# Where the 16-bit weight copies of a two-layer encoder are made, and from which queue they are loaded

## The chip, the cores and the metric

The kernel runs on all 8 cores of one Trainium2 chip, as one program launched once. The metric is device time in microseconds (us) of the slowest core; lower is better. No core talks to another: each works on its own 6,144 output rows, and they share only the chip's memory system.

## The reference

Two request batches go through the same two layers. Everything is computed from f32 inputs; the kernel keeps the operands of its matrix products in 16 bits.

```python
def encoder_layer(x, w_in, pool_w, pool_scale, conv_w, w_out, w_gate, w_up, w_down, g1, g2, g3, g4):
    u = rmsnorm(x, g1) @ w_in                 # (S,1024) @ (1024,6144): pool, B, C, V, gate a, gate b
    pool, B, C, V, ga, gb = split(u, 6)
    y_a = pool_scale * concat(centred_mean_minus_self(pool_g, w) @ pool_w[g]   # w = 2, 4, 8, 16
                              for g in range(4))
    y_b = B * dwconv3_centred(C * V)
    m = sigmoid(ga) * y_a + sigmoid(gb) * y_b
    x = x + rmsnorm(m @ w_out, g2)            # (1024,1024)
    f = rmsnorm(x, g3)
    hid = silu(f @ w_gate) * (f @ w_up)       # (1024,2816) each
    return x + rmsnorm(hid @ w_down, g4)      # (2816,1024)
```

## The kernel before

Each layer's rows are cut into 9 tiles of at most 768 rows (18 in all, tile 9 opening layer two), and every tile streams the layer's whole weights as 62 units of at most 128 x 2048 elements through eight slots: 24 for `w_in`, 4 for `w_out`, 22 for gate and up, 12 for `w_down`. A unit's load waits until TensorE has used the unit eight places earlier; GpSimd issues all loads. In the first tile of a layer (`FIRST_TILES`) a unit comes from the f32 inputs in a casting transfer, and ScalarE's queue stores the 16-bit copy from its slot to `w16`; the eight later tiles load that copy. The pool branch's weights are first multiplied with `pool_w` on TensorE ("fold", four products a layer, all eight during tile 0, through buffers inside `hid`). The order on TensorE is: `in` of tile n, first half of `down` of tile n-1 (`d0`), `out` of n, second half of `down` (`d1`), gate and up of n. GpSimd's program is in order, so a load also waits for the arithmetic ahead of it, and after `out` and `d1` it computes all row factors before it issues the loads.

Of the kernel before, what the change touches and what calls it, by code (L numbers as in the profile page):

```python
# [72 lines left out]
FIRST_TILES = (0, N // 2)  # L73
# [6 lines left out]
def unit_place(kind, i):  # L80
    return {"in": 0, "out": 24, "gu": 28, "d0": 50, "d1": 56}[kind] + i
# [40 lines left out]
def build_once(seen):  # L122
# [13 lines left out]
    w16 = nc.dram_tensor("w16", [DEPTH, 62, 128, 2048], BF16).ap()  # L136
    folded = nc.dram_tensor("folded", [DEPTH, KC, 128, 1024], F16).ap()
# [23 lines left out]
    names = ["pe_done", "act_done", "dve_done", "pool_done", "consts"]  # L161
    names += [f"slot_loaded{i}" for i in range(NS)] + [f"{k}{i}" for k in ("fold_loaded", "fold_stored") for i in range(2)]
    names += [f"slot_stored{i}" for i in range(NS)]
# [9 lines left out]
    with contextlib.ExitStack() as es:  # L173
# [27 lines left out]
        pe_done, act_done, dve_done, pool_done, consts = (sig[n] for n in names[:5])  # L201
        gains_loaded = [sig[f"gains_loaded{i}"] for i in range(4)]
        slot_stored = [sig[f"slot_stored{i}"] for i in range(NS)]
        slot_loaded = [sig[f"slot_loaded{i}"] for i in range(NS)]
# [3 lines left out]
        xr_loaded, om_stored = ([sig[f"{k}{b}"] for b in range(3)] for k in ("xr_loaded", "om_stored"))  # L208

# [17 lines left out]
        fold_in = [hid[:, 4 * i:4 * i + 4, :].rearrange("p a b -> p (a b)").bitcast(F16) for i in range(2)]  # L227
        fold_out = [hid[:, 8 + 4 * i:12 + 4 * i, :].rearrange("p a b -> p (a b)").bitcast(F16)[:, 0:2048] for i in range(2)]

        fold_wp = [hid[:, 16 + i, :].bitcast(F16)[:, 0:512] for i in range(2)]  # L230

        def tensor_program(e):
# [13 lines left out]
            def unit(kind, n, i):  # L246
                u = unit_no[(kind, n, i)]
                e.wait_ge(slot_loaded[u % NS].sem, slot_loaded[u % NS].at(u))
                return u % NS
# [14 lines left out]
            def fold(q):  # L264

                e.wait_ge(fold_loaded[q % 2].sem, fold_loaded[q % 2].at(q))
                for hf in range(2):
                    p = open_pair(("fold", q, hf))
                    for i4 in range(4):
                        for uc in range(2):  # L270
                            k = hf * 4 + i4
                            i = e.matmul(p[:, i4 * 256:i4 * 256 + 256],
                                         lhsT=fold_in[q % 2][:, uc * 1024 + k * 128:uc * 1024 + k * 128 + 128],
                                         rhs=fold_wp[q % 2][:, uc * 256:uc * 256 + 256],
                                         start=(uc == 0), stop=(uc == 1))
                    i.then_inc(pe_done.sem, pe_done.tick(("fold", q, hf)))
# [25 lines left out]
            for n in range(N + 1):  # L302
                if n < N:
                    t = TILES[n]
                    for b in range(len(blocks(t.w))):
                        e.wait_ge(h_turned[b].sem, h_turned[b].at(n))
                    for c in range(KC):
                        for i, names2 in enumerate((("V", "C"), ("gb", "B"), ("u", "ga"))):
                            s = unit("in", n, 3 * c + i)
                            for a in range(2):  # L310
                                project((names2[a], n, c), slot16(s)[:, a * 1024:a * 1024 + 1024], h_t, t.w)
                            used("in", n, 3 * c + i)
                        if n == 0 and c + 2 < 8:
                            fold(c + 2)
                for half in range(2):
# [31 lines left out]
        def scalar_program(e):  # L347
# [12 lines left out]
            def norm1_squares(n, b):  # L360
                nr = blocks(TILES[n].w)[b][1]
                e.wait_ge(xs_loaded[b].sem, xs_loaded[b].at(n))
                if n > 0:
                    e.wait_ge(pool_done.sem, pool_done.at(("r", 0, n - 1, b)))
                square_sum(xs[b % 2][0:nr, :], nr, 0, b, ("ss", 0, n, b))
# [8 lines left out]
            def fold_copy(q):  # L374
                for hf in range(2):
                    e.wait_ge(pe_done.sem, pe_done.at(("fold", q, hf)))
                    if q >= 2:
                        e.wait_ge(fold_stored[q % 2].sem, fold_stored[q % 2].at(q - 2))
                    e.activation(out=fold_out[q % 2][:, hf * 1024:hf * 1024 + 1024], in_=pair_of(("fold", q, hf))[:, :],
                                 func=AF.Copy).then_inc(act_done.sem, act_done.tick(("read", ("fold", q, hf))))  # L380

            def keep_weights(kind, n, i):

                if n in FIRST_TILES:
# [3 lines left out]
                    nel = unit_size(kind, i)  # L388
                    e.dma_start(out=w16[TILES[n].layer, unit_place(kind, i)][:, 0:nel], in_=slots[s][:, 0:nel]).then_inc(
                        slot_stored[s].sem, slot_stored[s].tick(u, 16))  # L390

            for b in range(len(blocks(TILES[0].w))):
                norm1_squares(0, b)
                if b % 2 == 1 and b < 4:
                    fold_copy(b // 2)
            for n in range(N + 1):
                if n < N:
                    t = TILES[n]
                    for c in range(KC):
# [15 lines left out]
                        if n == 0 and c + 2 < 8:  # L415
                            fold_copy(c + 2)
                if n > 0:
                    for i in range(6):
                        keep_weights("d0", n - 1, i)
                    for b, (a, nr) in enumerate(blocks(TILES[n - 1].fw)):  # L420
# [13 lines left out]
                if n > 0:  # L434
                    for i in range(6):
                        keep_weights("d1", n - 1, i)
                    for b, (a, nr) in enumerate(blocks(TILES[n - 1].fw)):
# [3 lines left out]
                if n < N:  # L441
                    t = TILES[n]
                    for j in range(JC):
# [5 lines left out]
                        keep_weights("gu", n, j)  # L449
                        if n + 1 < N and j % 3 == 1 and j // 3 < len(blocks(TILES[n + 1].w)):  # L450
                            norm1_squares(n + 1, j // 3)

        def vector_program(e):
# [22 lines left out]
            def norm1(n, b):  # L476
# [5 lines left out]
                scaled_by_r(0, xs[b % 2][0:nr, :], nr, b, g_pre[0], ("h", n, b))  # L482
# [22 lines left out]
            for n in range(N + 1):  # L505
# [53 lines left out]
                if n > 0:  # L559
                    for b, (a, nr) in enumerate(blocks(TILES[n - 1].fw)):  # L560
# [37 lines left out]
                if n < N:  # L598
                    t = TILES[n]
                    if n == 0:  # L600
                        for b in range(2):
                            e.wait_ge(fold_stored[b].sem, fold_stored[b].at(6 + b))
# [11 lines left out]
        def gpsimd_program(e):  # L614
# [6 lines left out]
            def load(u):  # L621
# [5 lines left out]
                s = u % NS  # L627
                if u >= NS:
                    e.wait_ge(pe_done.sem, pe_done.at(("used", u - NS)))
                    if units[u - NS][1] in FIRST_TILES:  # L630
                        e.wait_ge(slot_stored[s].sem, slot_stored[s].at(u - NS))
                nel = unit_size(kind, i)
                if n not in FIRST_TILES:
                    e.dma_start(out=slots[s][:, 0:nel], in_=w16[l, unit_place(kind, i)][:, 0:nel]).then_inc(  # L634
                        slot_loaded[s].sem, slot_loaded[s].tick(u, 16))
                elif kind == "in" and i % 3 == 2:
                    q = l * 4 + i // 6
                    e.wait_ge(fold_stored[q % 2].sem, fold_stored[q % 2].at(q))
                    e.dma_start(out=slot16(s)[:, 0:1024], in_=folded[l, i // 3]).then_inc(
# [10 lines left out]
                else:  # L650
                    e.dma_start(out=slots[s][:, 0:nel], in_=w_d[l, int(kind[1]), i][:, 0:nel]).then_inc(
                        slot_loaded[s].sem, slot_loaded[s].tick(u, 16))

# [47 lines left out]
            def load_fold(q):  # L701
                if q >= 2:
                    e.wait_ge(pe_done.sem, pe_done.at(("fold", q - 2, 1)))
                e.dma_start(out=fold_in[q % 2][:, 0:2048], in_=w_pt[q // 4, q % 4]).then_inc(
                    fold_loaded[q % 2].sem, fold_loaded[q % 2].tick(("first", q), 16))
                e.dma_start(out=fold_wp[q % 2], in_=w_pw[q // 4, q % 4]).then_inc(
                    fold_loaded[q % 2].sem, fold_loaded[q % 2].tick(q, 16))

            load_fold(0)
            load_gain(0, 0)  # L710
            load_fold(1)
            load(0)
            e.wait_ge(dve_done.sem, dve_done.at("mhalf"))
            for b, (a, nr) in enumerate(blocks(TILES[0].w)):
                norm1_rstd(0, b)
                if b == 1:
                    load(1)
                    load(2)
                if b == 3:
                    load(3)  # L720
            for u in range(4, NS):
# [7 lines left out]
            for n in range(N + 1):  # L729
                if n < N:  # L730
                    t = TILES[n]
                    f0 = col0(t)
                    for c in range(KC):
                        for i in range(3):
                            after("in", n, 3 * c + i)
                        if n == 0 and c + 4 < 8:
                            load_fold(c + 4)
# [16 lines left out]
                if n < N:  # L754
                    bl = blocks(TILES[n].fw)
                    for b, (a, nr) in enumerate(bl):
                        rstd(1, n, b, nr, 4 * EPS)
# [3 lines left out]
                    for i in range(4):  # L761
                        after("out", n, i)
# [4 lines left out]
                if n > 0:  # L767
                    for b, (a, nr) in enumerate(blocks(TILES[n - 1].fw)):
                        rstd(3, n - 1, b, nr, EPS)
                    for i in range(6):  # L770
                        after("d1", n - 1, i)
# [3 lines left out]
                if n < N:  # L775
                    if n == N // 2 - 1:
                        load_gain(1, 0)
                    for j in range(JC):
                        after("gu", n, j)
                        if n + 1 < N and j % 3 == 1 and j // 3 < len(blocks(TILES[n + 1].w)):  # L780
                            norm1_rstd(n + 1, j // 3)

        def sync_program(e):
            def load_xs(n, b):
# [5 lines left out]
                if b >= 2:  # L790
# [4 lines left out]
                e.dma_start(out=xs[b % 2][0:nr, :], in_=layer_in[t.layer][t.in_row + a:t.in_row + a + nr, :]).then_inc(  # L795
# [11 lines left out]
            def load_xr(key):  # L807
# [4 lines left out]
                if k >= 3:  # L812
# [21 lines left out]
            def store_fold(q):  # L834
                e.wait_ge(act_done.sem, act_done.at(("read", ("fold", q, 1))))
                for c2 in range(2):
                    e.dma_start(out=folded[q // 4, 2 * (q % 4) + c2].rearrange("p (k h) -> p k h", k=KC),
                                in_=fold_out[q % 2].rearrange("p (k h) -> p k h", k=KC)[:, :, c2 * 128:c2 * 128 + 128]).then_inc(
# [3 lines left out]
            load_xs(0, 0)  # L842
            load_xs(0, 1)
            for b in range(nb0):
                turn(("h", 0, b), h_turned, h_t)
                if b + 2 < nb0:
                    load_xs(0, b + 2)
                if b % 2 == 1 and b < 4:
                    store_fold(b // 2)
            for n in range(N + 1):  # L850
# [3 lines left out]
                if n == 0:  # L854
                    for q in range(2, 8):
                        store_fold(q)
                if n < N:
# [152 lines left out]
```

## Time and profile before

| what | value |
|---|---|
| time, median of 3 runs (lowest to highest) | 5667.23 us (5607.25 to 6393.64) |
| the profiled execution, its own time | 5587.75 us |
| its span | 5586.2 us |
| TensorE matmul busy | 5206.2 us (93%) |
| VectorE, GpSimd, ScalarE busy | 2388.2, 1368.1, 1216.0 us |
| TensorE's granted clock, by core | 0.971 to 0.976 of full speed |
| moved by DMA | 961.28 MB, 172 GB/s on average |
| chain that ended last | TensorE 81%, DMA 10%, GpSimd 3%, VectorE 2% |

The profile is one execution on the slowest core. Busy time is a share of the whole span; what a stretch is bound by is read from that stretch's own idle time on TensorE and from what ended it. The table of stretches below gives for each engine its busy time and instructions, then the clock granted to TensorE (1.00 is full speed), the mean busy share of the 16 DMA engines (slightly over 1 where packets overlap) and the bytes moved a second.

### The profile page before, as it was taken

The page shows a single profiled execution, that of the slowest core. Times are in us where ns is not written, and L with a number is a line of the kernel's source. Part 1 is how long each engine was busy: PE and PEld are TensorE (multiplying, and loading weights), DVE is VectorE, ACT ScalarE, POOL GpSimd, SP SyncE. Part 2 cuts the span into 40 slices and gives each one's busy share as a digit, 9 for nine tenths or more (in the row PEclk, how much of TensorE's full clock was granted, in tenths as well). Part 3 has the DMA queues.
Part 4 walks back from the last instruction along what each step waited for, and adds up shares of the span by engine and source line. Part 5 has one row for each costly group of instructions (what it writes and reads, how often), then busy time and mean ns, then how long its engine had stood idle before and what let it go on. Part 6 is the DMA issues. An engine that isn't in the chain of part 4 may idle for free.

```text
span 5586.2 us, 86859 instructions; the slowest of 8 cores (5506.4 to 5586.2 us)
## 1 busy us (share of the span) xinstructions
PE 5206.2 (93%) x32444; PEld 3188.6 (57%) x32444; DVE 2388.2 (43%) x2715; ACT 1216.0 (22%) x1971; POOL 1368.1 (24%) x2465
## 2 busy tenths in 40 slices
PE   5579899989999999999998899999999999999999
PEld 3345465756465656556564545666655656564655
DVE  3315344444535353535453352535354535344442
ACT  2111222222222222221212121222222122222221
POOL 2212222221312222222332121222222222222131
PEclk9789999999999999999999899999999999999999
DMA  9994846464554646373789866373737374746453
GB/s 202 203 195 128 220 137 192 153 191 144 160 169 147 199 146 201 119 207 109 219 214 224 182 161 202 123 229 123 226 97 213 132 208 137 208 131 194 132 177 129
DMA packets 475596, 961.28 MB, mean 172 GB/s; under 512 B 248528, under 2 KB 249584, under 8 KB 475184
## 3 DMA queue, kind: packets, MB, share of 16 engines
q0 software_dynamic: 167584, 584.33, 36.4%
q1 hardware_dynamic: 289744, 307.42, 21.0%
q10 hardware_dynamic: 17856, 63.97, 3.4%
q8 instruction: 266, 4.36, 0.3%
q14 instruction: 146, 1.20, 0.1%
HBM read 801.97 MB, written 169.08 MB: 174 GB/s over the span
## 4 chain that ended last, share of the span: by engine, by line
PE 81%; DMA 10%; POOL 3%; DVE 2%; issue 2%; ACT 1%; SPq 0%; another core or an unknown queue 0%; ACTq 0%; DVEq 0%; POOLq 0%
PE pair L260 64%; PE pair L290 12%; PE pair L331 4%; DMA slot<-w 4%; DMA w<-slot 2%; DMA xs<-x 1%; POOL rst L667 1%; POOL ssq L665 1%; DVE om L461 1%; ACT junk L357 1%; DMA xs<-xin 1%; DVE ht L461 1%; DMA slot<-w_d 1%; DMA h_t<-ht 1%; DVE om L464 0%
## 5 line engine op out<-in xcount | busy, mean ns | idle before, releaser
L260 PE MATMUL pair<-h_t,slot 128*128 128x384 f16 (+4 forms) x13824 | 2027.9, 310 | 63.1 <-DMA h_t<-ht 51.6
L260 PE MATMUL pair<-f_t,slot 128*128 128x320 f16 (+2 forms) x12672 | 1868.0, 311 | 129.2 <-ACT tmp L447 52.5
L260 PEld LDWEIGHTS pair<-h_t,slot 128*128 128x128 f16 x13824 | 1355.4, 98 | 732.0 <-issue 66.9
L260 PEld LDWEIGHTS pair<-f_t,slot 128*128 128x128 f16 x12672 | 1245.3, 98 | 751.7 <-issue 140.8
L634 POOL DMA_DIRECT2D slot<-w x992 | 537.3, 543 | 2676.0 <-PE pair L260 2222.3
L290 PE MATMUL pair<-slot,hid 128*128 128x512 bf16 x4268 | 964.1, 387 | 131.9 <-DMA slot<-w 86.3
L464 DVE TENSOR_TENSOR hid<-pair,tmp 128x640 bf16<-128x640 f32 (+2 forms) x396 | 343.3, 870 | 1340.4 <-PE pair L260 1247.8
L290 PEld LDWEIGHTS pair<-slot,hid 128*128 128x128 bf16 x4268 | 421.2, 99 | 666.8 <-issue 194.8
L447 ACT ACTIVATE tmp<-pair 128x640 f32<-128x640 f32 (+2 forms) x396 | 292.9, 741 | 1441.2 <-PE pair L260 1287.4
L411 ACT ACTIVATE mix<-pair 128x768 f32<-128x768 f32 (+4 forms) x288 | 214.5, 745 | 774.6 <-PE pair L260 774.6
L461 DVE SCALAR_TENSOR_TENSOR om<-pair,rst,g_post 128x1024 f32<-128x1024 f32 (+1 forms) x194 | 196.8, 1014 | 433.2 <-POOL rst L667 428.4
L331 PE MATMUL pair<-slot,m_t 128*128 128x512 bf16 (+1 forms) x1552 | 340.9, 381 | 19.7 <-POOL hist L744 19.7
L461 DVE SCALAR_TENSOR_TENSOR mix<-mix,pair 128x768 f32<-128x768 f32 (+4 forms) x144 | 125.4, 871 | 541.9 <-PE pair L260 541.9
L741 POOL TENSOR_TENSOR m_t<-tmp 128x640 bf16<-128x640 f32 (+2 forms) x144 | 234.8, 1631 | 390.1 <-DVE tmp L461 389.8
L461 DVE SCALAR_TENSOR_TENSOR tmp<-mix,cs,tmp 128x640 f32<-128x640 f32 (+2 forms) x288 | 269.7, 936 | 33.0 <-DVE tmp L527 0.5
L357 ACT ACTIVATE junk<-pair 128x1024 bf16<-128x1024 f32 (+1 forms) x194 | 157.3, 811 | 579.5 <-PE pair L290 390.2
L667 POOL TENSOR_TENSOR rst<-ssq,mhalf 128x1 f32<-128x1 f32 (+1 forms) x394 | 263.5, 669 | 59.6 <-POOL ssq L665 2.1
L331 PEld LDWEIGHTS pair<-slot,m_t 128*128 128x128 bf16 (+1 forms) x1552 | 152.3, 98 | 205.5 <-issue 24.8
L464 DVE TENSOR_TENSOR om<-om,xr 128x1024 f32<-128x1024 f32 x194 | 237.8, 1226 | 40.7 <-DVE om L461 32.9
L541 DVE TENSOR_TENSOR_SCAN tmp<-mix,first_sum 128x640 f32<-128x640 f32 (+2 forms) x144 | 237.8, 1651 | 15.3 <-DVE first_sum L538 0.5
L409 ACT ACTIVATE mix<-pair,cs 128x768 f32<-128x768 f32 (+4 forms) x144 | 120.4, 836 | 565.5 <-PE pair L260 565.5
L665 POOL TENSOR_SCALAR ssq<-ssq 128x1 f32<-128x1 f32 (+1 forms) x394 | 143.5, 364 | 334.4 <-ACT junk L357 309.8
(45 smaller groups left out, 1760.9 us busy)
## 6 DMA issues: line engine op xcount, KB each, us to landing
slot<-w POOLq DMA_DIRECT2D x960, 512.0 KB, 4.2
w<-slot ACTq DMA_DIRECT2D x120, 512.0 KB, 10.5
xmid<-om SPq DMA_DIRECT2D x96, 512.0 KB, 3.0
xr<-xmid SPq DMA_DIRECT2D x96, 512.0 KB, 7.3
xr<-xin SPq DMA_DIRECT2D x48, 512.0 KB, 8.1
x<-om SPq DMA_DIRECT2D x48, 512.0 KB, 5.9
xr<-x SPq DMA_DIRECT2D x48, 512.0 KB, 6.6
yout<-om SPq DMA_DIRECT2D x48, 512.0 KB, 5.0
```

What stands on the lines that cost most here:

```text
L260: i = e.matmul(p[:, a * 512:a * 512 + hw], lhsT=w[:, k * 128:k * 128 + 128], rhs=rhs[:, k, a * hw:a * hw + hw], start=(k == 0), stop=(k == ...
L290: i = e.matmul(ps[b // 2][0:nr, (b % 2) * 512:(b % 2) * 512 + 512], lhsT=hid[:, j, a:a + nr], rhs=slots[s][:, (j % 4) * 512:(j % 4) * 512 ...
L331: i = e.matmul(p[0:nr, hf * 512:hf * 512 + 512], lhsT=m_t[:, k, a:a + nr], rhs=slots[s][:, (k % 2) * 1024 + hf * 512:(k % 2) * 1024 + hf * ...
L357: e.activation(out=junk[0:nr, 0:src.shape[-1]], in_=src, func=AF.Square, accum_out=ssq[0:nr, kind, b:b + 1]).then_inc(act_done.sem, act_do ...
L411: i = e.activation(out=dst, in_=src, func=AF.Tanh, scale=0.5)
L447: e.activation(out=flat(tmp[j % 4][:, 0:t.fw], t.fw), in_=halves(pair_of(("g", n, j)), t.fw), func=AF.Silu).then_inc(act_done.sem, act_don ...
L461: return e.scalar_tensor_tensor(out=out, in0=in0, scalar=scalar, in1=in1, op0=op0, op1=op1)
L464: return e.tensor_tensor(out=out, in0=in0, in1=in1, op=op)
L541: step(e.tensor_tensor_scan(out=ws, data0=buf[:, U, f0 + half - 1:f0 + half - 1 + fw], data1=buf[:, U, f0 - half - 1:f0 - half - 1 + fw], ...
L634: e.dma_start(out=slots[s][:, 0:nel], in_=w16[l, unit_place(kind, i)][:, 0:nel]).then_inc(slot_loaded[s].sem, slot_loaded[s].tick(u, 16))
L667: step(e.tensor_tensor(out=rst[0:nr, kind, b:b + 1], in0=a, in1=mhalf[0:nr, :], op=ALU.pow), event or ("r", kind, n, b))
L741: step(e.tensor_tensor(out=m_t[:, c, 0:t.fw], in0=tmp[2 * (c % 2)][:, 0:t.fw], in1=tmp[2 * (c % 2) + 1][:, 0:t.fw], op=ALU.add), ("m", n, c))
```

## The change

- In layer one, a unit is loaded from the f32 inputs, cast on the way, in every tile up to a tile of its own (`keep_tile`, 1 to 4), and stored from its slot only in that tile; later tiles load the copy. Tile 0 stores nothing.
- For layer two, all 62 units are cast from memory to memory by GpSimd's queue during gate and up of tiles 4 to 7 (`convert`); tile 9 and all after it load the copies.
- Loads of 16-bit copies are issued by ScalarE (`load16`), those of f32 weights still by GpSimd (`load`).
- Layer two's four folds move from tile 0 to tiles 2 to 5, with buffers in `o0`.
- In tile 0 the x blocks go to six buffers of their own (`xs`, `xr`, `om`), loaded at once; the first loads are in another order.
- After `out` and `d1`, slot loads are issued before the last block's row factor, no longer behind all of them.

```diff
-FIRST_TILES = (0, N // 2)
+CONVERT_FROM = 4
+FOLD_TILES = (2, 3, 4, 5)
+def keep_tile(kind, i):
+    return (1, 2, 2, 3, 3, 4)[(unit_place(kind, i) + (0 if kind in ("in", "gu") else 46)) % 6]
...
+        def x_buf(n, b):
+            return xs[b % 2] if n > 0 else (xs + xr + om)[b]
...
+            def load16(was):
+                u = unit_no[was] + NS
+                if u >= len(units):
+                    return
+                kind, n, i = units[u]
+                l = TILES[n].layer
+                s = u % NS
+                if l == 1 or n > keep_tile(kind, i):
+                    e.wait_ge(pe_done.sem, pe_done.at(("used", u - NS)))
+                    if TILES[was[1]].layer == 0 and was[1] == keep_tile(was[0], was[2]):
+                        e.wait_ge(slot_stored[s].sem, slot_stored[s].at(u - NS))
...
+                    e.dma_start(out=in_slot(s, kind, unit_size(kind, i)), in_=kept(l, kind, i)).then_inc(
+                        slot_loaded16[s].sem, slot_loaded16[s].tick(u, 16))
             def keep_weights(kind, n, i):
-                if n in FIRST_TILES:
+                if TILES[n].layer == 0 and n == keep_tile(kind, i):
...
                         for i in range(3):
                             keep_weights("in", n, 3 * c + i)
+                        for i in range(3):
+                            load16(("in", n, 3 * c + i))
...
                         e.wait_ge(pe_done.sem, pe_done.at(("out", n, b)))
+                        if b == len(bl) - 1:
+                            for i in range(4):
+                                load16(("out", n, i))
...
                         keep_weights("gu", n, j)
+                        if j > 0:
+                            load16(("gu", n, j - 1))
...
             def load(u):
+                if l == 1 or n > keep_tile(kind, i):
+                    return
...
-                if n not in FIRST_TILES:
-                    e.dma_start(out=slots[s][:, 0:nel], in_=w16[l, unit_place(kind, i)][:, 0:nel]).then_inc(
-                        slot_loaded[s].sem, slot_loaded[s].tick(u, 16))
...
+            def convert(k):
+                if k < 62:
+                    kind, i = converted_units()[k]
...
+                        e.dma_start(out=kept(1, kind, i), in_=src[:, 0:nel]).then_inc(converted.sem, converted.tick("all", 16))
...
                     for b, (a, nr) in enumerate(bl):
+                        if b == len(bl) - 1:
+                            for i in range(4):
+                                after("out", n, i)
                         rstd(1, n, b, nr, 4 * EPS)
                         if b >= 1:
                             rstd(2, n, b - 1, bl[b - 1][1], EPS)
                     rstd(2, n, len(bl) - 1, bl[-1][1], EPS)
-                    for i in range(4):
-                        after("out", n, i)
...
                     for j in range(JC):
                         after("gu", n, j)
+                        if CONVERT_FROM <= n < N // 2 - 1 and j % 11 != 10:
+                            convert((n - CONVERT_FROM) * 20 + j - j // 11)
...
-            load_xs(0, 0)
-            load_xs(0, 1)
+            for b in range(nb0):
+                load_xs(0, b)
```

## Rows read from the trace of the kernel before

**Rows 1.** Busy time by stretch, slowest core; columns as told above.

```profile
core 6: us, PE busy (x) PEld busy (x) DVE busy (x) ACT busy (x) POOL busy (x), PEclk, DMA share, GB/s
0.00:100.00 100.00, 45.90 (x298) 31.55 (x299) 26.52 (x30) 22.56 (x30) 26.72 (x51) 1.00 0.95 187
...
200.00:300.00 100.00, 49.78 (x286) 28.87 (x285) 32.27 (x31) 18.48 (x31) 22.13 (x41) 0.74 0.80 190
300.00:400.00 100.00, 73.90 (x520) 51.59 (x518) 19.06 (x22) 15.32 (x24) 12.46 (x26) 0.88 1.13 191
...
1000.00:2700.00 1700.00, 1646.46 (x10242) 1004.12 (x10240) 762.67 (x870) 382.39 (x618) 421.64 (x760) 0.99 0.53 162
...
3000.00:3100.00 100.00, 77.35 (x495) 50.49 (x494) 29.09 (x34) 17.60 (x33) 20.85 (x40) 0.89 1.03 220
3100.00:3200.00 100.00, 81.01 (x508) 51.30 (x507) 29.98 (x35) 14.55 (x20) 16.41 (x29) 0.87 0.87 188
```

**Rows 2.** TensorE's waits, whole span: us in total, times, longest us.

```profile
PE pair L290 <- DMA slot<-w: 86.3, 15, 10.2
```

**Rows 3.** DMA queues from 0 to 450 us: packets, MB, share of 16 engines.

```profile
q10 hardware_dynamic: 7200, 26.22, 16.9%
```

More of the change, by code:

```diff
@@ L80, in unit_place, with converted_units @@
 def unit_place(kind, i):
-    return {"in": 0, "out": 24, "gu": 28, "d0": 50, "d1": 56}[kind] + i
+    return {"in": 0, "gu": 24, "out": 0, "d0": 4, "d1": 10}[kind] + i
+def keep_tile(kind, i):
+    return (1, 2, 2, 3, 3, 4)[(unit_place(kind, i) + (0 if kind in ("in", "gu") else 46)) % 6]
+def converted_units():
+    return ([("in", i) for i in range(24)] + [("out", i) for i in range(4)] + [("gu", j) for j in range(JC)]
+            + [(f"d{half}", i) for half in range(2) for i in range(6)])
 def all_units():
@@ L135, in build_once @@
     xmid = nc.dram_tensor("xmid", [DEPTH, ROWS_OUT[0], D], F32).ap()
-    w16 = nc.dram_tensor("w16", [DEPTH, 62, 128, 2048], BF16).ap()
-    folded = nc.dram_tensor("folded", [DEPTH, KC, 128, 1024], F16).ap()
+    w_f16 = nc.dram_tensor("w_f16", [DEPTH, 46, 128, 2048], F16).ap()
+    w_bf16 = nc.dram_tensor("w_bf16", [DEPTH, 16, 128, 2048], BF16).ap()
     layer_in, layer_out = (xin, x1), (x1, yout)
@@ L159, in build_once @@
     xr_no = {x: i for i, x in enumerate(xr_order)}
-    names = ["pe_done", "act_done", "dve_done", "pool_done", "consts"]
+    names = ["pe_done", "act_done", "dve_done", "pool_done", "consts", "converted"]
     names += [f"slot_loaded{i}" for i in range(NS)] + [f"{k}{i}" for k in ("fold_loaded", "fold_stored") for i in range(2)]
-    names += [f"slot_stored{i}" for i in range(NS)]
+    names += [f"{k}{i}" for k in ("slot_stored", "slot_loaded16_") for i in range(NS)]
     names += [f"{k}{b}" for k in ("xs_loaded", "h_turned", "f_turned") for b in range(NBMAX)]
@@ L200, in build_once @@
             sig[n].sem = es.enter_context(nc.semaphore(n))
-        pe_done, act_done, dve_done, pool_done, consts = (sig[n] for n in names[:5])
+        pe_done, act_done, dve_done, pool_done, consts, converted = (sig[n] for n in names[:6])
         gains_loaded = [sig[f"gains_loaded{i}"] for i in range(4)]
         slot_stored = [sig[f"slot_stored{i}"] for i in range(NS)]
+        slot_loaded16 = [sig[f"slot_loaded16_{i}"] for i in range(NS)]
         slot_loaded = [sig[f"slot_loaded{i}"] for i in range(NS)]
@@ L208, in build_once, with kept, in_slot @@
         xr_loaded, om_stored = ([sig[f"{k}{b}"] for b in range(3)] for k in ("xr_loaded", "om_stored"))
+        def kept(l, kind, i, nel=None):
+            nel = nel or unit_size(kind, i)
+            return (w_f16 if kind in ("in", "gu") else w_bf16)[l, unit_place(kind, i)][:, 0:nel]
+        def in_slot(s, kind, nel):
+            return (slot16(s) if kind in ("in", "gu") else slots[s])[:, 0:nel]
         def slot16(i):
@@ L225, in col0, with scratch @@
             return HB + t.in_off
-        fold_in = [hid[:, 4 * i:4 * i + 4, :].rearrange("p a b -> p (a b)").bitcast(F16) for i in range(2)]
-        fold_out = [hid[:, 8 + 4 * i:12 + 4 * i, :].rearrange("p a b -> p (a b)").bitcast(F16)[:, 0:2048] for i in range(2)]
-        fold_wp = [hid[:, 16 + i, :].bitcast(F16)[:, 0:512] for i in range(2)]
+        def x_buf(n, b):
+            return xs[b % 2] if n > 0 else (xs + xr + om)[b]
+        def scratch(q):
+            if q < 4:
+                both = hid[:, 8 * (q % 2):8 * (q % 2) + 8, :].rearrange("p a b -> p (a b)")
+            else:
+                both = o0[:, :, :].rearrange("p a b -> p (a b)").bitcast(BF16)
+            both = both.bitcast(F16)
+            return both[:, 0:2048], both[:, 2048:2560], both[:, 2560:4608]
         def tensor_program(e):
@@ L247, in unit @@
                 u = unit_no[(kind, n, i)]
-                e.wait_ge(slot_loaded[u % NS].sem, slot_loaded[u % NS].at(u))
+                if n > keep_tile(kind, i):
+                    e.wait_ge(slot_loaded16[u % NS].sem, slot_loaded16[u % NS].at(u))
+                else:
+                    e.wait_ge(slot_loaded[u % NS].sem, slot_loaded[u % NS].at(u))
                 return u % NS
@@ L312, in tensor_program @@
                             used("in", n, 3 * c + i)
-                        if n == 0 and c + 2 < 8:
+                        if n == 0 and c < 2:
                             fold(c + 2)
+                        if n in FOLD_TILES and c == 3:
+                            fold(4 + n - FOLD_TILES[0])
                 for half in range(2):
@@ L378, in fold_copy @@
                         e.wait_ge(fold_stored[q % 2].sem, fold_stored[q % 2].at(q - 2))
-                    e.activation(out=fold_out[q % 2][:, hf * 1024:hf * 1024 + 1024], in_=pair_of(("fold", q, hf))[:, :],
+                    e.activation(out=scratch(q)[2][:, hf * 1024:hf * 1024 + 1024], in_=pair_of(("fold", q, hf))[:, :],
                                  func=AF.Copy).then_inc(act_done.sem, act_done.tick(("read", ("fold", q, hf))))
+            def load16(was):
[9 more added lines that the diff above has]
+                        e.wait_ge(slot_stored[s].sem, slot_stored[s].at(u - NS))
+                    if (kind, n, i) == ("in", N // 2, 0):
+                        e.wait_ge(converted.sem, converted.at("all"))
+                        for b in range(2):
+                            e.wait_ge(fold_stored[b].sem, fold_stored[b].at(6 + b))
+                    e.dma_start(out=in_slot(s, kind, unit_size(kind, i)), in_=kept(l, kind, i)).then_inc(
+                        slot_loaded16[s].sem, slot_loaded16[s].tick(u, 16))
             def keep_weights(kind, n, i):
-                if n in FIRST_TILES:
+                if TILES[n].layer == 0 and n == keep_tile(kind, i):
                     u = unit_no[(kind, n, i)]
@@ L387, in keep_weights @@
                     e.wait_ge(slot_loaded[s].sem, slot_loaded[s].at(u))
-                    nel = unit_size(kind, i)
-                    e.dma_start(out=w16[TILES[n].layer, unit_place(kind, i)][:, 0:nel], in_=slots[s][:, 0:nel]).then_inc(
+                    e.dma_start(out=kept(0, kind, i), in_=in_slot(s, kind, unit_size(kind, i))).then_inc(
                         slot_stored[s].sem, slot_stored[s].tick(u, 16))
@@ L393, in scalar_program @@
                 norm1_squares(0, b)
-                if b % 2 == 1 and b < 4:
-                    fold_copy(b // 2)
+            fold_copy(0)
+            fold_copy(1)
             for n in range(N + 1):
@@ L414, in scalar_program @@
                             keep_weights("in", n, 3 * c + i)
-                        if n == 0 and c + 2 < 8:
+                        for i in range(3):
+                            load16(("in", n, 3 * c + i))
+                        if n == 0 and c < 2:
                             fold_copy(c + 2)
+                        if n in FOLD_TILES and c == 3:
+                            fold_copy(4 + n - FOLD_TILES[0])
                 if n > 0:
+                    bl = blocks(TILES[n - 1].fw)
                     for i in range(6):
                         keep_weights("d0", n - 1, i)
-                    for b, (a, nr) in enumerate(blocks(TILES[n - 1].fw)):
+                    for i in range(3):
+                        load16(("d0", n - 1, i))
+                    for b, (a, nr) in enumerate(bl):
+                        if b == len(bl) - 1:
+                            for i in range(3, 6):
+                                load16(("d0", n - 1, i))
                         e.wait_ge(dve_done.sem, dve_done.at(("o0", n - 1, b)))
@@ L434, in scalar_program @@
                 if n > 0:
+                    bl = blocks(TILES[n - 1].fw)
                     for i in range(6):
                         keep_weights("d1", n - 1, i)
-                    for b, (a, nr) in enumerate(blocks(TILES[n - 1].fw)):
+                    for i in range(3):
+                        load16(("d1", n - 1, i))
+                    for b, (a, nr) in enumerate(bl):
+                        if b == len(bl) - 1:
+                            for i in range(3, 6):
+                                load16(("d1", n - 1, i))
                         e.wait_ge(pe_done.sem, pe_done.at(("d1", n - 1, "block", b)))
@@ L559, in vector_program @@
                 if n > 0:
+                    if n in FOLD_TILES:
+                        q = 4 + n - FOLD_TILES[0]
+                        e.wait_ge(fold_stored[q % 2].sem, fold_stored[q % 2].at(q))
                     for b, (a, nr) in enumerate(blocks(TILES[n - 1].fw)):
@@ L627, in load @@
                 s = u % NS
+                if l == 1 or n > keep_tile(kind, i):
+                    return
                 if u >= NS:
                     e.wait_ge(pe_done.sem, pe_done.at(("used", u - NS)))
-                    if units[u - NS][1] in FIRST_TILES:
+                    if TILES[units[u - NS][1]].layer == 0 and units[u - NS][1] == keep_tile(units[u - NS][0], units[u - NS][2]):
                         e.wait_ge(slot_stored[s].sem, slot_stored[s].at(u - NS))
                 nel = unit_size(kind, i)
-                if n not in FIRST_TILES:
-                    e.dma_start(out=slots[s][:, 0:nel], in_=w16[l, unit_place(kind, i)][:, 0:nel]).then_inc(
-                        slot_loaded[s].sem, slot_loaded[s].tick(u, 16))
[L636 to L639, printed above, removed]
+                if kind == "in" and i % 3 == 2:
+                    if n == 0:
+                        e.wait_ge(fold_stored[i // 6 % 2].sem, fold_stored[i // 6 % 2].at(i // 6))
+                    e.dma_start(out=slot16(s)[:, 0:1024], in_=kept(l, kind, i, 1024)).then_inc(
                         slot_loaded[s].sem, slot_loaded[s].tick(("first", u), 16))
@@ L652, in load @@
                         slot_loaded[s].sem, slot_loaded[s].tick(u, 16))
+            def convert(k):
+                if k < 62:
+                    kind, i = converted_units()[k]
+                    nel = unit_size(kind, i)
+                    if kind == "in" and i % 3 == 2:
+                        e.dma_start(out=kept(1, kind, i)[:, 1024:2048], in_=w_in[1, i, 1]).then_inc(
+                            converted.sem, converted.tick("all", 16))
+                    elif kind == "in":
+                        e.dma_start(out=kept(1, kind, i).rearrange("p (a b) -> p a b", a=2),
+                                    in_=w_in[1, i].rearrange("a p b -> p a b")).then_inc(converted.sem, converted.tick("all", 16))
+                    else:
+                        src = {"gu": w_gu, "out": w_out, "d0": w_d, "d1": w_d}[kind][1]
+                        src = src[int(kind[1]), i] if kind[0] == "d" else src[i]
+                        e.dma_start(out=kept(1, kind, i), in_=src[:, 0:nel]).then_inc(converted.sem, converted.tick("all", 16))
             def after(kind, n, i):
@@ L701, in load_fold @@
             def load_fold(q):
-                if q >= 2:
+                if 2 <= q < 4:
                     e.wait_ge(pe_done.sem, pe_done.at(("fold", q - 2, 1)))
-                e.dma_start(out=fold_in[q % 2][:, 0:2048], in_=w_pt[q // 4, q % 4]).then_inc(
+                if q >= 4:
+                    t = FOLD_TILES[0] + q - 4
+                    e.wait_ge(dve_done.sem, dve_done.at(("od0", t - 2, len(blocks(TILES[t - 2].fw)) - 1)))
+                e.dma_start(out=scratch(q)[0], in_=w_pt[q // 4, q % 4]).then_inc(
                     fold_loaded[q % 2].sem, fold_loaded[q % 2].tick(("first", q), 16))
-                e.dma_start(out=fold_wp[q % 2], in_=w_pw[q // 4, q % 4]).then_inc(
+                e.dma_start(out=scratch(q)[1], in_=w_pw[q // 4, q % 4]).then_inc(
                     fold_loaded[q % 2].sem, fold_loaded[q % 2].tick(q, 16))
+            load_gain(0, 0)
+            load(0)
             load_fold(0)
-            load_gain(0, 0)
-            load_fold(1)
-            load(0)
             e.wait_ge(dve_done.sem, dve_done.at("mhalf"))
@@ L717, in gpsimd_program @@
                     load(1)
-                    load(2)
                 if b == 3:
-                    load(3)
-            for u in range(4, NS):
+                    load_fold(1)
+            for u in range(2, NS):
                 load(u)
@@ L735, in gpsimd_program @@
                             after("in", n, 3 * c + i)
-                        if n == 0 and c + 4 < 8:
-                            load_fold(c + 4)
+                        if n in FOLD_TILES and c == 0:
+                            load_fold(4 + n - FOLD_TILES[0])
                         if n > 0 and c == 0:
@@ L767, in gpsimd_program @@
                 if n > 0:
-                    for b, (a, nr) in enumerate(blocks(TILES[n - 1].fw)):
+                    bl = blocks(TILES[n - 1].fw)
+                    for i in range(3):
+                        after("d1", n - 1, i)
+                    for b, (a, nr) in enumerate(bl):
+                        if b == len(bl) - 1:
+                            for i in range(3, 6):
+                                after("d1", n - 1, i)
                         rstd(3, n - 1, b, nr, EPS)
-                    for i in range(6):
-                        after("d1", n - 1, i)
                     if n == N // 2:
@@ L789, in load_xs @@
                         e.wait_ge(om_stored[k].sem, om_stored[k].at(("upto", n, b, k)))
-                if b >= 2:
+                if n > 0 and b >= 2:
                     e.wait_ge(dve_done.sem, dve_done.at(("h", n, b - 2)))
@@ L794, in load_xs @@
                     e.wait_ge(dve_done.sem, dve_done.at(("h", n - 1, pb - 1)))
-                e.dma_start(out=xs[b % 2][0:nr, :], in_=layer_in[t.layer][t.in_row + a:t.in_row + a + nr, :]).then_inc(
+                e.dma_start(out=x_buf(n, b)[0:nr, :], in_=layer_in[t.layer][t.in_row + a:t.in_row + a + nr, :]).then_inc(
                     xs_loaded[b].sem, xs_loaded[b].tick(n, 16))
@@ L811, in load_xr @@
                 k = xr_no[key]
-                if k >= 3:
+                if k < 3:
+                    e.wait_ge(dve_done.sem, dve_done.at(("h", 0, 2 + k)))
+                else:
                     was = xr_order[k - 3]
@@ L836, in store_fold @@
                 for c2 in range(2):
-                    e.dma_start(out=folded[q // 4, 2 * (q % 4) + c2].rearrange("p (k h) -> p k h", k=KC),
-                                in_=fold_out[q % 2].rearrange("p (k h) -> p k h", k=KC)[:, :, c2 * 128:c2 * 128 + 128]).then_inc(
+                    e.dma_start(out=kept(q // 4, "in", 3 * (2 * (q % 4) + c2) + 2, 1024).rearrange("p (k h) -> p k h", k=KC),
+                                in_=scratch(q)[2].rearrange("p (k h) -> p k h", k=KC)[:, :, c2 * 128:c2 * 128 + 128]).then_inc(
                         fold_stored[q % 2].sem, fold_stored[q % 2].tick(q, 16))
             nb0 = len(blocks(TILES[0].w))
-            load_xs(0, 0)
-            load_xs(0, 1)
+            for b in range(nb0):
+                load_xs(0, b)
             for b in range(nb0):
                 turn(("h", 0, b), h_turned, h_t)
[L846 to L849, printed above, removed]
+            store_fold(0)
+            store_fold(1)
             for n in range(N + 1):
@@ L854, in sync_program @@
                 if n == 0:
-                    for q in range(2, 8):
+                    for q in range(2, 4):
                         store_fold(q)
+                if n in FOLD_TILES:
+                    store_fold(4 + n - FOLD_TILES[0])
                 if n < N:
```

12 lines of the change are left out of this document (7 added, 5 removed).

## The prediction

> In mid-run TensorE sets the time: from 1000 to 2700 us it is busy 1646 of 1700 us, with the DMA engines at 0.53. At the openings of the two layers transfers set it. In three of the first four 100 us stretches TensorE idles 54, 50 and 26 us, 130 us together, with DMA at 0.80 to 1.13; in tile 9, from 3000 to 3200 us, it idles 42 us at a DMA share of 0.87 to 1.03 [rows 1].
>
> The change takes the stores, 16.9% of the DMA engines' time up to 450 us, or 76 us of all sixteen, out of tile 0 [rows 3], and half of the folds with them. It takes the casts and stores out of tile 9, and loads all x blocks of tile 0 at once. I expect 80 of the 130 us back. The clock, granted at 0.74 and 0.88 in the stretches behind those waits, costs 50 x 0.26 + 74 x 0.12 = 22 us; 15 come back. Of tile 9's 42 us, and 77 x 0.11 + 81 x 0.13 = 19 us of clock, 50 come back [rows 1]. In the down product TensorE waits 15 times for a 16-bit unit, 86.3 us in all [rows 2]: its load stands on GpSimd behind all row factors, and now goes out as soon as the last block of the product before is done; 65 come back. Together 210 us.
>
> Against that, tiles 1 to 4 carry casts and stores, and 4 to 7 memory-to-memory casts, on a DMA share of 0.53 [rows 1], and ScalarE waits in order for stores to land before some loads: 45 us. Net 165 us of the 5587 us profiled: 5420 us.
>
> The strongest way to no gain: each of tiles 1 to 4, with nearly the traffic of tile 9, loses what tile 9 lost, 42 + 19 us [rows 1], 244 us in all against 210 us gained, which ends near 5620 us.
>
> I predict 5420 us, with a range of 5320 to 5560 us, and chances of 0.70 for faster by over 2%, 0.24 for within 2% and 0.06 for slower.

## The result and the profile after

The kernel became slower; whether by more or by less than 2% the interval leaves open.

| | before | after |
|---|---|---|
| median (lowest to highest) | 5637.24 us (5575.65 to 6393.64), 4 runs | 5830.84 us (5736.09 to 6282.41), 4 runs |
| ratio after / before | | 1.0263, 95% interval 1.0137 to 1.0389 |
| profiled execution, its own time | 5587.75 us | 5740.68 us |
| its span, slowest core | 5586.2 us | 5739.1 us |
| span, mean of the 8 cores | 5554.3 us | 5706.4 us |
| TensorE busy / idle in the span | 5206.2 / 380.0 us | 5217.5 / 521.6 us |

The medians include executions in which one die ran at a lower granted clock; the ratio leaves them out on both sides. Between the two profiled executions the span grew by 152.9 us, and TensorE's idle time by 141.6 us: the loss is waiting, not work.

The head of the page after:

```profile
span 5739.1 us, 86749 instructions; the slowest of 8 cores (5654.9 to 5739.1 us)
PE 5217.5 (91%) x32444; PEld 3195.1 (56%) x32444; DVE 2377.3 (41%) x2715; ACT 1217.0 (21%) x1971; POOL 897.7 (16%) x1642
```

Stretches of the kernel after, for the stretches of [rows 1]; tile 9's gate and up now begins near 3205 us, so 3200 to 3400 us answers to 3000 to 3200 us:

```profile
core 7: us, PE busy (x) PEld busy (x) DVE busy (x) ACT busy (x) POOL busy (x), PEclk, DMA share, GB/s
0.00:100.00 100.00, 45.52 (x276) 30.22 (x277) 23.89 (x29) 22.25 (x30) 28.32 (x54) 0.90 1.04 177
200.00:300.00 100.00, 73.60 (x522) 51.37 (x521) 32.00 (x31) 23.27 (x38) 23.17 (x44) 0.86 0.85 159
300.00:400.00 100.00, 100.00 (x650) 63.42 (x649) 44.86 (x49) 20.23 (x26) 26.00 (x39) 1.00 0.81 152
1000.00:2700.00 1700.00, 1443.81 (x8865) 875.89 (x8863) 655.86 (x744) 336.58 (x542) 262.68 (x488) 0.93 0.76 173
3200.00:3300.00 100.00, 93.12 (x654) 64.09 (x652) 36.73 (x41) 22.11 (x38) 9.78 (x24) 0.97 0.71 211
3300.00:3400.00 100.00, 100.00 (x630) 61.40 (x629) 50.78 (x56) 20.01 (x25) 11.49 (x15) 1.00 0.35 127
```

The two openings improved: TensorE's idle time in the three early stretches fell from 130 to 81 us, and in tile 9's two from 42 to 7 us. The line that was quiet before is the bad one now: from 1000 to 2700 us TensorE is idle 256 us of 1700 instead of 54, with DMA at 0.76 instead of 0.53. The stores' queue up to 450 us [rows 3] is nearly empty, and no row of TensorE's waits names a 16-bit unit in the down product any more [rows 2]. Of the transfers it waits there for f32 units of `w_d` alone, twice, 3.9 us together.

```profile
q10 hardware_dynamic: 576, 2.10, 1.1%
```

To see which tiles lost, take the time from a tile's first `in` product to the next tile's, from the timeline of matmuls, as the mean of the eight cores of the profiled execution. The columns are us against the kernel before, and "start" is the time ahead of the first product; the tiles are of different widths, so only differences are shown. The four lower lines are the experiments of the next section. Each line is one execution. In the runs that the first experiment's ratio counts, the mean span of the kernel before lay between 5557 and 5595 us, so sums that differ by 20 us cannot be told apart.

```
                                       start  tile 0  1-3  4-6  7-8  tile 9  10-17   sum
after                                    -18     -64  +71 +169  +18     -39    +12  +150
casts to memory in the in stage          -19     -66  +78  +45   +8     -38    +15   +21
no casts to memory                       -19     -66  +75  +23  +13     -40    +19    +5
copies stored in tile 0                  -20     -12  +16 +144  +19     -39    +15  +123
in the in stage, and stored in tile 0    -20     -16  +33  +21  +12     -39    +12    +3
```

Gains of 121 us (start, tile 0, tile 9) stand against 169 us lost in tiles 4 to 6, which hold 60 of the 62 casts from memory to memory, and 71 us in tiles 1 to 3, which hold most of the repeated casting loads and stores.

Where in the tile? Stretches of the kernel before: the `in` stages of tiles 5 and 6 (first and third row) and their gate and up:

```profile
1640.00:1740.00 100.00, 100.00 (x757) 73.87 (x755) 61.22 (x83) 22.17 (x31) 24.37 (x42) 1.00 0.38 124
...
1820.00:1915.00 95.00, 91.11 (x658) 64.71 (x656) 29.81 (x34) 21.00 (x33) 20.54 (x41) 0.98 0.73 222
1920.00:2025.00 105.00, 105.00 (x739) 72.09 (x738) 59.26 (x80) 22.57 (x30) 25.83 (x44) 1.00 0.34 113
...
2103.00:2198.00 95.00, 92.20 (x668) 65.64 (x667) 29.64 (x34) 20.66 (x33) 20.09 (x41) 0.98 0.78 231
```

The same stages of the same tiles in the kernel after:

```profile
1650.00:1750.00 100.00, 100.00 (x760) 74.14 (x758) 59.71 (x81) 23.56 (x33) 12.91 (x20) 1.00 0.44 139
...
1853.00:2020.00 167.00, 104.18 (x700) 71.18 (x698) 38.72 (x44) 21.65 (x34) 15.17 (x30) 0.80 1.05 173
2025.00:2130.00 105.00, 105.00 (x739) 72.03 (x738) 59.42 (x80) 22.58 (x30) 13.37 (x20) 1.00 0.33 116
...
2200.00:2382.00 182.00, 102.37 (x703) 70.64 (x701) 36.60 (x41) 22.34 (x36) 16.65 (x35) 0.79 1.06 177
```

The `in` stage is untouched. Gate and up, which already held the DMA engines 0.73 to 0.78 of its time, stands at 1.05, and takes 167 and 182 us for about 700 matmuls, where 95 us had held 658 and 668. The clock granted in it is 0.80 and 0.79, a mix of its two levels (1.2 and 2.4 GHz), as TensorE waits again and again.

How fuller DMA engines stop TensorE: transfers of tile 5's gate and up, before (1820 to 1915 us) and after (1853 to 2020 us); the last number is the median us from issue to landing.

```profile
slot<-w POOLq DMA_DIRECT2D x26, 512.0 KB, 5.1
xs<-xin SPq DMA_DIRECT2D x5, 512.0 KB, 4.5
...
h_t<-ht SPq DMA_TRANSPOSE x6, 4.0
```

```profile
q0 software_dynamic: 928, 9.18, 37.4%
...
slot<-w_f ACTq DMA_DIRECT2D x22, 512.0 KB, 16.2
...
xs<-xin SPq DMA_DIRECT2D x5, 512.0 KB, 22.3
...
h_t<-ht SPq DMA_TRANSPOSE x6, 41.1
```

The casts (the only traffic of q0 here) take 37.4% of the engines' time, 62 us of all sixteen. A transpose lands after 41.1 us instead of 4.0, an x block after 22.3 instead of 4.5. SyncE issues both, in order, and a transpose can hold it: two of the six took 32.8 and 36.8 us to issue, and the x load behind each went out only then. The first of the two (start us, us, what):

```profile
1890.58 32.82 SPq L905 DMA_TRANSPOSE h_t<-ht  x1
1923.49 0.85 SPq L896 DMA_DIRECT2D xs<-xin  x1
```

Now the waits, TensorE's from 1500 to 2450 us and ScalarE's in tile 5's gate and up, and the pieces of the chain of waits there (start us, us, what):

```profile
PE pair L293 <- ACT tmp L519: 86.5, 5, 28.5
PE pair L293 <- DMA h_t<-ht: 66.2, 3, 41.7
```

```profile
ACT junk L392 <- DMA xs<-xin: 68.8, 2, 36.7
```

```profile
1877.55 2.31 SPq L905
...
1879.95 47.65 DMA xs<-xin
...
1928.94 0.60 ACT tmp L519
...
1929.67 16.96 PE pair L293 x112
```

Read it backwards: TensorE cannot go on until ScalarE has read a gate product (`tmp`, the SiLU) out of its buffer; ScalarE, in order, was to square the next tile's x block first (`junk`, line 392), and that block came 47.65 us after it was issued. Then the next tile's `in` stage waits for `h_t`.

### The profile page after: what moved, and what is told of

It is laid out like the page before. It is cut to its first block, busy times and chain, and to the rows that moved or that the text cites. A ratio compares the mean times of both kernels' runs of the same rounds, so it can differ in the third digit from the quotient of the medians.

```text
span 5739.1 us, 86749 instructions; the slowest of 8 cores (5654.9 to 5739.1 us)
## 1 busy us (share of the span) xinstructions
PE 5217.5 (91%) x32444; PEld 3195.1 (56%) x32444; DVE 2377.3 (41%) x2715; ACT 1217.0 (21%) x1971; POOL 897.7 (16%) x1642
## 3 DMA queue, kind: packets, MB, share of 16 engines
q0 software_dynamic: 50672, 149.64, 16.2%
## 4 chain that ended last, share of the span: by engine, by line
PE 77%; DMA 10%; SPq 5%; DVE 2%; issue 2%; another core or an unknown queue 2%; POOL 1%; ACT 1%; ACTq 0%; DVEq 0%; POOLq 0%
PE pair L293 63%; PE pair L323 9%; SPq L905 5%; PE pair L366 5%; DMA xs<-xin 3%; DMA xr<-xmid 3%; DVE om L536 1%; DMA yout<-om 1%; DMA x<-om 1%; DVE om L539 1%; DMA h_t<-ht 1%; POOL rst L760 1%; DMA f_t<-ht 1%; ACT junk L392 0%
## 5 line engine op out<-in xcount | busy, mean ns | idle before, releaser
L293 PE MATMUL pair<-f_t,slot 128*128 128x320 f16 (+2 forms) x12672 | 1910.7, 315 | 358.8 <-DMA f_t<-ht 147.4
L293 PEld LDWEIGHTS pair<-f_t,slot 128*128 128x128 f16 x12672 | 1258.7, 100 | 1012.3 <-issue 398.4
L323 PE MATMUL pair<-slot,hid 128*128 128x512 bf16 x4268 | 931.4, 379 | 22.2 <-DVE om L536 16.9
L758 POOL TENSOR_SCALAR ssq<-ssq 128x1 f32<-128x1 f32 (+1 forms) x394 | 115.3, 293 | 1678.6 <-ACT junk L392 1658.5
L539 DVE TENSOR_TENSOR mix<-pair,mix 128x768 f32<-128x768 f32 (+4 forms) x144 | 125.9, 874 | 292.0 <-PE pair L293 267.1
```

What stands on the lines that cost most here:

```text
L293: i = e.matmul(p[:, a * 512:a * 512 + hw], lhsT=w[:, k * 128:k * 128 + 128], rhs=rhs[:, k, a * hw:a * hw + hw], start=(k == 0), stop=(k == ...
L323: i = e.matmul(ps[b // 2][0:nr, (b % 2) * 512:(b % 2) * 512 + 512], lhsT=hid[:, j, a:a + nr], rhs=slots[s][:, (j % 4) * 512:(j % 4) * 512 ...
L539: return e.tensor_tensor(out=out, in0=in0, in1=in1, op=op)
```

## The experiments

The theories: (T) the casts from memory to memory collide with gate and up's own transfers; (R1) their traffic costs as much wherever it is put; (R2) the repeated casting loads of tiles 1 to 4 and ScalarE's waits for stores, or the loads' place in ScalarE's program, cost it.

### The casts moved to the `in` stage

```diff
                         if c + 2 < KC:
                             hist_in(n, c + 2)
+                        if CONVERT_FROM <= n < N // 2 - 1:
+                            for k in range(2):
+                                convert((n - CONVERT_FROM) * 16 + 2 * c + k)
...
-                        if CONVERT_FROM <= n < N // 2 - 1 and j % 11 != 10:
-                            convert((n - CONVERT_FROM) * 20 + j - j // 11)
```

> The same 62 casts from memory to memory in the same four tiles, but two per column chunk of the in stage (16 a tile) instead of 20 in gate and up. Theory, the casts collide in gate and up: before the change the DMA engines' share there was 0.73 and 0.78 (tiles 5 and 6) and only 0.34 and 0.38 in the in stage. A tile's 20 casts stretched gate and up of tiles 4, 5 and 6 from 116, 102 and 100 us to 157, 171 and 184 us, 195 us in all; these come back but for some 20 us that the in stage loses, and the kernel ends at 5540 to 5590 us, at or a little under the kernel before. Rival 1, the amount of traffic costs it wherever it is put: tiles 4 to 7 lose the same, 5720 to 5760 us. Rival 2, the casting loads of tiles 1 to 4 and ScalarE's waits for stores cost it: no change, 5740 us.

Measured: ratio to the kernel before 0.9985 (0.9953 to 1.0018), the profiled execution 5618.95 us. The runs that the ratio counts took 5595 to 5619 us, 5 to 29 us more than the range that T gave. The `in` stage and gate and up of tile 5, then the `in` stage of tile 6, and two transfers of that gate and up:

```profile
1668.00:1780.00 112.00, 103.79 (x767) 75.65 (x765) 64.96 (x88) 24.75 (x34) 21.24 (x35) 0.97 0.88 170
1862.00:1966.00 104.00, 95.91 (x690) 67.73 (x688) 38.31 (x43) 21.88 (x34) 5.35 (x13) 0.97 0.70 226
1970.00:2075.00 105.00, 105.00 (x739) 72.10 (x737) 60.68 (x82) 22.59 (x31) 20.54 (x34) 1.00 0.82 175
```

```profile
xs<-xin SPq DMA_DIRECT2D x5, 512.0 KB, 5.5
...
h_t<-ht SPq DMA_TRANSPOSE x6, 5.0
```

The same bytes move, the DMA share of the `in` stage goes to 0.82 to 0.88, and in tile 6 TensorE does not wait there at all; x blocks and transposes land in 5.5 and 5.0 us again. On the eight cores tiles 4 to 6 give back 124 us of 169. R1 and R2 fall as the cause of the loss. The edit also thins the casts out, to 16 a tile from 20. By an estimate from the 62 us above, which 18 casts took, 16 would still ask for about 55 us of all sixteen engines, 0.58 of a gate and up of 95 us that is already at 0.73 to 0.78. So thinning alone should not have saved it, but no run put 16 casts into gate and up.

### No casts from memory to memory

```diff
-                        e.wait_ge(converted.sem, converted.at("all"))
...
-                    e.dma_start(out=in_slot(s, kind, unit_size(kind, i)), in_=kept(l, kind, i)).then_inc(
+                    e.dma_start(out=in_slot(s, kind, unit_size(kind, i)), in_=kept(0, kind, i)).then_inc(
...
-                            convert((n - CONVERT_FROM) * 20 + j - j // 11)
```

> No casts from memory to memory at all: layer two loads the 16-bit copies of layer one's weights instead of its own, which leaves out the conversion and changes layer two's numbers; every load, store and product keeps its place and size. It prices the casts. Theory, the casts cost most of the loss: tiles 4, 5 and 6 were 36, 95 and 81 us longer than before and tiles 7 and 8 together 24 us, so 5739 less about 225 us, 5500 to 5540 us. Rival 2, the casting loads of tiles 1 to 4 and their stores, or the loads' new place in ScalarE's program: at most 40 us less, 5700 us or more.

Measured: 5586.46 us in the profiled execution, a single time, so there is no interval; 154 us under the kernel after. R2 is excluded as the main cause. T's size was wrong by 46 to 86 us: it counted on 225 of the 236 us that tiles 4 to 8 had lost on the slowest core. As a mean of the cores these tiles had lost 187 us, and only 151 of them are the casts'. Tiles 4 to 6 keep 23 us and tiles 7 and 8 keep 13. So the full price of the casts is some 150 us. In the `in` stage they cost about 16 us (+21 against +5 in the table), which one execution each cannot tell from none.

### Layer one's copies all stored in tile 0

```diff
 def keep_tile(kind, i):
-    return (1, 2, 2, 3, 3, 4)[(unit_place(kind, i) + (0 if kind in ("in", "gu") else 46)) % 6]
+    return 0
```

> Layer one's copies are all stored in tile 0 again, as in the kernel before, so that tiles 1 to 4 load 16-bit copies and store nothing; the casts from memory to memory stay in gate and up of tiles 4 to 7. Rival 2, the casting loads and stores of tiles 1 to 4 cost the loss: about 5590 us. Theory, the casts from memory to memory do: tiles 1 to 3, together 62 us longer than before, give that back, tile 0, 74 us shorter than before, gives up about as much, tile 4 is lighter by a sixth of its casting loads, and the kernel stays within 5700 to 5770 us, with gate and up of tiles 5 and 6 still near 171 and 184 us.

Measured: ratio to before 1.0185 (1.0114 to 1.0256), the profiled execution 5709.6 us: still slow, as T expects, and far from R2's 5590 us. Tiles 1 to 3 give back 55 us, tile 0 takes 52; tiles 4 to 6 stay 144 us longer than before, and gate and up of tiles 5 and 6 take 155 and 166 us as a mean of the cores, against 99 and 99 before and 158 and 167 after. The repeated casting loads and stores thus have a price of their own, but spreading them only moved that price out of tile 0. It shows behind `out`: TensorE's waits for the transposes of `f_t` from 440 to 1560 us, in the kernel after and in this one (the kernel before has none):

```profile
PE pair L293 <- DMA f_t<-ht: 65.4, 4, 28.3
```

```profile
PE pair L293 <- DMA f_t<-ht: 22.9, 3, 19.9
```

### Both at once

The edits of the first and the third experiment together.

> Both costs undone at once: the casts from memory to memory two per column chunk of the in stage of tiles 4 to 7, and layer one's copies all stored in tile 0, so that tiles 1 to 4 load 16-bit copies. With the in stage alone the kernel took 5595 to 5619 us, level with the kernel before, though tile 0 and tile 9 are together over 100 us shorter; in the trace the f_t transposes behind out of tiles 1 to 4 then hold TensorE for 103 us, against 23 us with the copies stored in tile 0, and none before. Theory, the casting loads and stores of tiles 1 to 4 are the second cost and add to the first: tiles 2 to 4 give back about 75 us, tile 0 and tile 1 take about 50, the kernel ends at 5550 to 5585 us, 0.990 to 0.997 of before. Rival, the earlier slot loads behind out and their new place on ScalarE's queue hold the transposes, whatever the loads carry: no better than 5595 us.

Measured: ratio to before 0.9981 (0.9946 to 1.0016), the profiled execution 5606.33 us, 12 runs. That is no better than the first experiment alone, as the rival expects. The rival's reason holds for a part at most, since the wait for `f_t` in tiles 1 to 4 did fall from 102.9 us with the first edit alone to

```profile
PE pair L293 <- DMA f_t<-ht: 28.6, 4, 22.1
```

The kernel before has no such wait, so the loads' new time and queue may well hold the rest; no run changed these alone. By the table, tiles 1 to 3 give back 45 us and tiles 4 to 6 another 24, and tile 0 takes 50: 18 us better in the sum of the mean core, and not resolved in the time of the slowest core, whose span in this profile was 34 us above the next core's. The theory's own range, 0.990 to 0.997, was not met clearly.

## Why the prediction was wrong

The prediction was 5420 us: 210 us of gains less 45 us of costs. The measured ratio was 1.0263 (1.0137 to 1.0389).

**The main cause.** The 62 casts of layer two's weights from memory to memory were put into gate and up of tiles 4 to 7, the stage with the fullest DMA engines. With the same casts moved to the `in` stage of the same tiles the kernel took 0.9985 (0.9953 to 1.0018) of the time before; without any such casts, layer two reading layer one's copies, it took 5586.46 us, against 5740.68 us with them in gate and up. Their place, with 20 in a tile's gate and up against 16 in its `in` stage, then costs about 130 us, and the whole slowdown is about 150 us. In gate and up the next tile's x blocks and transposes move as well. In tile 5 x blocks landed after 22.3 us instead of 4.5 and transposes after 41.1 instead of 4.0, single transposes held SyncE for up to 36.8 us with the next x load behind them, ScalarE and TensorE stood still for these, and the stage went from about 100 to about 160 us in tiles 5 and 6.

**The step that failed** is the one on costs: "tiles 1 to 4 carry casts and stores, and 4 to 7 memory-to-memory casts, on a DMA share of 0.53 ...: 45 us". The 0.53 was the mean from 1000 to 2700 us. By stage the trace of before had 0.34 to 0.38 in `in` and 0.73 to 0.78 in gate and up. Worked out: the 18 casts issued in tile 5's gate and up occupied all sixteen DMA engines for about 62 us (37.4% of 167 us), which on a stage of 95 us is another 0.65, so 0.73 becomes about 1.4, and the stage has to stretch. Tiles 1 to 8, which this term was to cover, became 258 us longer as a mean of the cores, 151 of them by the casts, and not 45.

**The early gains** held in the main. Start and tile 0 gave 82 us and tile 9 gave 39, 121 us together as a mean of the cores, against 145 forecast (80, 15 and 50).

**The casting loads of tiles 1 to 4** were under-priced as well. Tiles 1 to 3 became 71 us longer, and with all copies stored in tile 0 again they were 16 us longer, while tile 0 gave up 52 of its 64 us. Spreading the stores moved that cost and hardly lowered it: with the casts in the `in` stage, the kernel took 0.9985 of before with the stores spread, and 0.9981 with them in tile 0. With both changes undone, the casts in the `in` stage and the copies stored in tile 0, tiles 1 to 8 and 10 to 17 were together 78 us longer than before; what holds them is not shown.

**The down product's waits** for 16-bit units, of which the prediction took 65 us as gain, left the profile and brought nothing. Tiles 10 to 17 are 12 us longer than before, not shorter. TensorE's waits in steady state, first of before, then of after, both from 3630 to 5400 us:

```profile
PE pair L290 <- DMA slot<-w: 34.1, 6, 8.3
```

```profile
PE pair L293 <- DVE om L536: 35.9, 11, 6.4
```

The wait for the weights became a wait of about the same size at the first gate and up products, which need the buffers that VectorE empties. VectorE was itself kept waiting, in the same stretch, for the residual blocks that SyncE loads (before: 0.7 us, once):

```profile
DVE om L539 <- DMA xr<-xmid: 56.0, 15, 11.7
```

These loads stand behind the transposes of `f_t` in SyncE's program, whose issue took 2954 ns as a median there, against 1482 before. They are on the chain that ended last: SyncE has 5% of it in the page after, at the line of the transposes, and 0% in the page before. That the earlier 16-bit loads slow the transposes is argued: no run moved these loads alone.

**The strongest way to no gain** named the wrong traffic: it gave the loss to the casting loads and stores of tiles 1 to 4, by tile 9's price, and ended at 5620 us. Those tiles did lose, 71 us in tiles 1 to 3, but the larger loss came from the transfers that touch no buffer of the core and that no engine waits for until tile 9. The effect itself was in the trace of before, in tile 9 from 3000 to 3200 us, where casting loads and stores filled the DMA engines (us to landing, last):

```profile
xs<-x SPq DMA_DIRECT2D x6, 512.0 KB, 21.9
...
h_t<-ht SPq DMA_TRANSPOSE x6, 30.6
```

**ScalarE's queue** for the 16-bit loads is not the cause of the 150 us: with it, and without the casts to memory, the kernel took 5586.46 us. Whether it has a share in what tiles 1 to 8 and 10 to 17 still lose is open, since no run changed the queue alone.

## What to carry to other kernels

Background traffic is not free because nothing waits for it: price it in DMA time by the stage that it is put in, not by the mean share of the span, and put it where the stage's own transfers are few. Here the same 62 casts cost some 150 us in a stage at 0.75, and about 16 us, hardly more than the spread, in one at 0.36, where they were also a little thinner. Look too for a stretch of the kernel before that already has such traffic: its landings and waits are the price. And before a wait's length is counted as a gain, look for what arrives next behind it: a wait of 34.1 us went, and one of 35.9 us came.

## What the runs showed of the hardware

In tile 5's gate and up, with the DMA engines full, transposes suffered most: their median landing went from 4.0 to 41.1 us, tenfold, while loads of 16-bit units went from 5.1 to 16.2 us. The casts' packets were long there: 928 packets took 37.4% of 16 engines for 167 us, 1.08 us each, as a mean. More than half of all packets were small, 6062 of 11191 under 512 B. The Trainium skill, in "DMA: Bandwidth & Descriptors", section "Queues, rings and completion order", says that each DMA engine takes turns between its queues a whole packet at a time; by that rule a transpose's many small packets each wait behind long ones. That agrees with the tenfold landing here, but it is argued, since no run changed the packets' size alone.

The issue of a transpose also became longer, not only its landing, and a landing counts from the start of the issue. SyncE's issues of the `h_t` transposes from 1500 to 2450 us, first of before, then of after, then with the casts moved to the `in` stage (least, median and greatest ns):

```profile
L804 SPq DMA_TRANSPOSE h_t<-ht x19: 1177/1233/1726, 1541.9 to 2439.8; - x19
```

```profile
L905 SPq DMA_TRANSPOSE h_t<-ht x17: 1177/1666/36804, 1525.1 to 2327.0; - x17
```

```profile
L906 SPq DMA_TRANSPOSE h_t<-ht x17: 1177/1237/1248, 1569.3 to 2231.3; - x17
```

So with the casts in gate and up one transpose could hold SyncE's whole program, with the loads and stores behind it, for up to 36.8 us, and with the same casts in the `in` stage none held it for more than 1.25 us. The `f_t` transposes behind `out` were held as well: from 440 to 1520 us their issue took 3637 ns as a median and 25099 at most, against 1592 and 15027 before. The casting loads of tiles 1 to 4 are not the whole reason, since with all copies stored in tile 0, and so without these loads, it still took 3244 and 16658. What that run shares with the kernel after, and not with the kernel before, are the earlier 16-bit loads from ScalarE's queue; that they are the reason was not tested alone.
